# Squares of three norms moved from ScalarE to GpSimd in a two-layer convolution and pooling trunk

**Profiler page.** How to read it: one execution, slowest core, us unless ns; L and a number is a source line. 1 busy time by engine, 2 the same in 40 slices (tenths; PEclk the granted TensorE clock), 3 DMA queues, 4 the chain that set the end, 5 groups by cost and what they waited for, 6 DMA issues and landing times.

```text
span 1442.2 us, 23868 instructions; the slowest of 8 cores (1418.7 to 1442.2 us)
## 1 busy us (share of the span) xinstructions
PE 1295.4 (90%) x8312; PEld 726.1 (50%) x8312; DVE 766.8 (53%) x1231; ACT 538.6 (37%) x985; POOL 66.3 (5%) x97
## 2 busy tenths in 40 slices
PE   1599797568999999999999989789999999999996
PEld 0245565233555555555555545455555555555552
DVE  1267363474675544344444566777544444445767
ACT  2254377666564321111111667787211111113343
POOL 0000000002220000000000000000000000000000
PEclk9699899688999999999999999899999999999998
DMA  7873776791000403937340003042140401200222
GB/s 143 183 169 48 133 137 113 115 164 30 1 1 1 88 1 60 179 63 123 61 83 4 1 10 79 1 89 55 34 88 1 67 1 23 44 1 1 44 96 95
DMA packets 58193, 94.86 MB, mean 66 GB/s; under 512 B 20448, under 2 KB 50272, under 8 KB 51168
## 3 DMA queue, kind: packets, MB, share of 16 engines
q0 software_dynamic: 17104, 67.69, 27.0%
q1 hardware_dynamic: 40976, 25.65, 7.3%
HBM read 144.11 MB, written 8.39 MB: 106 GB/s over the span
## 4 chain that ended last, share of the span: by engine, by line
PE 74%; DMA 9%; ACT 5%; DVE 4%; issue 4%; SPq 2%; POOL 0%; DVEq 0%; ACTq 0%; POOLq 0%
PE ps L809 20%; PE ps L798 20%; PE ps L824 19%; PE ps L784 4%; DMA sb<-x 3%; DMA sb<-sb 3%; DMA sb<-adaw 2%; PE ps L737 2%; PE ps L756 2%; PE ps L753 2%; SPq L531 2%; PE ps L770 1%; DMA sb<-w 1%; ACT sb L967 1%; DVE sb L1193 1%
## 5 line engine op out<-in xcount | busy, mean ns | idle before, releaser
L1193 DVE SCALAR_TENSOR_TENSOR sb<-ps,sb 128x416 f32<-128x416 f32 (+2 forms) x560 | 347.7, 638 | 40.1 <-PE ps L784 16.6
L798 PE MATMUL ps<-sb 128*128 128x416 bf16 (+2 forms) x1760 | 355.9, 344 | 2.5 <-ACT sb L967 2.1
L809 PE MATMUL ps<-sb 128*128 128x416 bf16 (+2 forms) x1760 | 351.2, 341 | 0.0
L824 PE MATMUL ps<-sb 128*128 128x416 bf16 (+2 forms) x1760 | 346.1, 336 | 5.3 <-DVE sb L1193 3.3
L1187 DVE TENSOR_TENSOR sb<-ps,sb 128x416 bf16<-128x416 f32 (+2 forms) x220 | 128.4, 584 | 410.0 <-PE ps L809 375.4
L999 ACT ACTIVATE sb<-ps 128x416 f32<-128x416 f32 (+2 forms) x220 | 112.1, 510 | 569.3 <-PE ps L798 565.5
L798 PEld LDWEIGHTS ps<-sb 128*128 128x128 bf16 x1760 | 169.5, 97 | 145.3 <-issue 9.0
L809 PEld LDWEIGHTS ps<-sb 128*128 128x128 bf16 x1760 | 168.5, 96 | 143.8 <-issue 1.9
L824 PEld LDWEIGHTS ps<-sb 128*128 128x128 bf16 x1760 | 168.8, 97 | 140.0 <-issue 10.1
L917 ACT ACTIVATE sb<-sb 128x416 bf16<-128x416 f32 (+5 forms) x240 | 121.0, 538 | 109.0 <-DVE sb L1193 46.7
L967 ACT ACTIVATE sb<-sb 128x416 bf16<-128x416 f32 (+2 forms) x120 | 86.0, 731 | 49.6 <-DVE sb L1117 49.4
(11 more groups left out here) (68 smaller groups left out, 746.5 us busy)
## 6 DMA issues: line engine op xcount, KB each, us to landing
sb<-adaw POOLq DMA_DIRECT2D x24, 1024.0 KB, 10.7
sb<-wg POOLq DMA_DIRECT2D x8, 1024.0 KB, 9.3
sb<-wu POOLq DMA_DIRECT2D x8, 1024.0 KB, 14.2
sb<-wd POOLq DMA_DIRECT2D x8, 1024.0 KB, 18.5
sb<-x SPq DMA_DIRECT2D x4, 1664.0 KB, 18.3
sb<-w POOLq DMA_DIRECT2D x6, 1024.0 KB, 15.5
y<-sb SPq DMA_DIRECT2D x3, 1664.0 KB, 6.7
sb<-sb SPq DMA_DIRECT2D x48, 65.5 KB, 3.1
```

The source lines that it names most:

```text
L798: m = e.matmul(cols(pair_banks(s)[0], n), ring[slot_of(L, p)][0][:, kc, fi * 128:(fi + 1) * 128], uv(k, j, kc), start=kc == 0, stop=kc == ...
L809: m = e.matmul(cols(pair_banks(s)[1], n), ring[slot_of(L, p)][1][:, kc, fi * 128:(fi + 1) * 128], uv(k, j, kc), start=kc == 0, stop=kc == ...
L824: m = e.matmul(bank_of(s)[:, :n], ring[slot_of(L, p)][2][:, fi, do * 128:(do + 1) * 128], z[:, fi, :n], start=fi == 0, stop=fi == nf - 1)
L1193: e.scalar_tensor_tensor(xv(k, j, c), cols(bank_of(s), n), gate, xv(k, j, c), ALU.mult, ALU.add).then_inc(dve_x.sem, 1)
```

**Old kernel.**

- time, median of 3 runs: 1447.0 us
- span of the profiled execution: 1442.2 us (slowest of 8 cores, 1418.7 to 1442.2 us)
- TensorE (PE) busy: 1295.4 us, 90%
- VectorE (DVE) busy: 766.8 us, 53%
- ScalarE (ACT) busy: 538.6 us, 37%
- GpSimd (POOL) busy: 66.3 us, 5%, 97 instructions
- squares on ScalarE, L917: x240, 121.0 us, 538 ns mean
- mean subtraction on GpSimd, L634: x24, 26.3 us, 1097 ns mean
- TensorE busy, 264 to 281 us: 6.45 of 17 us, granted clock 0.60
- TensorE busy, 324 to 341 us: 10.96 of 17 us, granted clock 0.80
- TensorE busy, 350 to 420 us: 68.51 of 70 us

**Task.**

```python
def rms_norm(x, g):
    y = xf * lax.rsqrt(jnp.mean(xf * xf, axis=-1, keepdims=True) + EPS)
    return y * g

def layer_norm(x, g, b):
    mu = jnp.mean(xf, axis=-1, keepdims=True)
    var = jnp.mean(jnp.square(xf - mu), axis=-1, keepdims=True)
    return (xf - mu) * lax.rsqrt(var + EPS) * g + b

def conformer_conv(h, ...):
    a, g = jnp.split(h @ w1 + b1, 2, axis=-1)
    u = depthwise_causal_conv(a * jax.nn.sigmoid(g), w_dw) + b_dw   # width 31
    u = jax.nn.silu(layer_norm(u, ln_g, ln_b))
    return u @ w2 + b2

def swiglu_ffn(h, w_gate, w_up, w_down):
    return (jax.nn.silu(h @ w_gate) * (h @ w_up)) @ w_down

for i in range(2):
    h = modulate(rms_norm(x, norm_mix_g[i]), sh_m, sc_m)
    y = conformer_conv(h, ...) if i == 0 else multiscale_pool(h, ...)
    x = x + (1.0 + g_m)[:, None, :] * y
    h = modulate(rms_norm(x, norm_ffn_g[i]), sh_f, sc_f)
    x = x + (1.0 + g_f)[:, None, :] * swiglu_ffn(h, ...)
return rms_norm(x, final_g)
```

**Modification.** The `sq` steps of a3, pm and f1 (120 of the 240 squares) are executed by GpSimd as an elementwise product of the chunk with itself, in GpSimd's walk of the same list; they have a semaphore of their own. The list itself, the buffers, the waits in front of each square and the squares of a1, f0 and fin are as before.

```diff
--- before.py
+++ after.py
@@ -131,6 +131,9 @@
 
 
 AFTER = 0.25
+
+
+SQ_POOL = ("a3", "pm", "f1")
 
 
 EARLY = [("pw1", 0, 0), ("pw1", 1, 0)]
@@ -424,7 +427,8 @@
         pe_out = Ev(sem("pe_out"), OUT)
         pe_q = Ev(sem("pe_q"), of("q"))
         act_csil = Ev(sem("act_csil"), [0])
-        act_sq = Ev(sem("act_sq"), of("sq"))
+        act_sq = Ev(sem("act_sq"), [s for s in of("sq") if s[1] not in SQ_POOL])
+        pool_sq = Ev(sem("pool_sq"), [s for s in of("sq") if s[1] in SQ_POOL])
         act_mean = Ev(sem("act_mean"), TILES)
         act_rt = Ev(sem("act_rt"), of("rt"))
         act_tb = Ev(sem("act_tb"), TBS)
@@ -455,6 +459,10 @@
 
         def ring_need(L, p):
             return 16 * RING_SLOT[:RING.index((L, p)) + 1].count(slot_of(L, p))
+
+        def squared(k, j, c):
+            s = ("sq", k, j, c)
+            return (pool_sq.sem, pool_sq.at[s]) if k in SQ_POOL else (act_sq.sem, act_sq.at[s])
 
         def sq_buf(k, j):
             if (k, j) == ("a3", 0):
@@ -633,6 +641,29 @@
                     e.wait_ge(act_tb.sem, act_tb.at[TBS[i - 2]])
                     e.tensor_tensor(cols(TB[i % 2], n), uv("a3", j, c), cols(MEAN, n), ALU.subtract).then_inc(pool_cen.sem, 1)
 
+                def square(s):
+                    _, k, j, c = s
+                    n = ncols(k, j)
+                    if c == 0:
+                        same = [t for t in STS if sq_buf(*t[1:]) is sq_buf(k, j)]
+                        i = same.index(("st", k, j))
+                        if i:
+                            e.wait_ge(pe_stat.sem, pe_stat.at[same[i - 1]])
+                        if k == "a3" and j == 0:
+                            e.wait_ge(dve_cm.sem, dve_cm.at["cm", NCH - 1, 3])
+                        if k == "a3" and j == 1:
+                            e.wait_ge(pe_out.sem, pe_out.at["conv", NCH - 1, NG - 1, 1])
+                        if k == "pm" and j == 0:
+                            e.wait_ge(pe_out.sem, pe_out.at["dn", 0, NP - 3, NTL - 1, NCH - 1])
+                    if k == "a3":
+                        e.wait_ge(d_v[c % 3], up_need(c, 1 if c >= 6 and j >= 3 else 0))
+                    if k == "pm":
+                        e.wait_ge(dve_x.sem, dve_x.at["dn", 0, NP - 1, j, c])
+                    if k == "f1":
+                        e.wait_ge(dve_x.sem, dve_x.at["mix", j, c])
+                    src = uv(k, j, c) if k == "a3" else xv(k, j, c)
+                    e.tensor_tensor(cols(sq_buf(k, j)[:, c], n), src, src, ALU.mult).then_inc(pool_sq.sem, 1)
+
                 ada(2)
                 ada(3)
                 e.wait_ge(d_x[0], 16)
@@ -655,6 +686,8 @@
                         weights(s[1], s[2])
                     elif s[0] == "ln" and s[1] >= 2:
                         centred(s)
+                    elif s[0] == "sq" and s[1] in SQ_POOL:
+                        square(s)
                     elif s[0] == "pool":
                         e.wait_ge(pe_out.sem, pe_out.at["dn", 0, NP - 3, NTL - 1, NCH - 1])
                         e.dma_start(out=PW, in_=pw_d.rearrange("p (g k c) -> p g k c", g=4, k=2)).then_inc(d_pw, 16)
@@ -729,11 +762,11 @@
                     if k == "a3":
                         bank_free(("var", k, j))
                         for c in range(NCH):
-                            e.wait_ge(act_sq.sem, act_sq.at["sq", k, j, c])
+                            e.wait_ge(*squared(k, j, c))
                             e.matmul(cols(bank_of(s), n), ONESD, uv(k, j, c), start=c == 0, stop=c == NCH - 1)
                     bank = bank_of(("var", k, j) if k == "a3" else s)
                     for c in range(NCH):
-                        e.wait_ge(act_sq.sem, act_sq.at["sq", k, j, c])
+                        e.wait_ge(*squared(k, j, c))
                         m = e.matmul(bank[:, :n], ONESD, sq_buf(k, j)[:, c, :n], start=c == 0, stop=c == NCH - 1)
                     m.then_inc(pe_stat.sem, 1)
 
@@ -895,26 +928,13 @@
                             e.wait_ge(pe_stat.sem, pe_stat.at[same[i - 1]])
                         if k == "a1":
                             e.wait_ge(d_x[j], 16)
-                        if k == "a3" and j == 0:
-                            e.wait_ge(dve_cm.sem, dve_cm.at["cm", NCH - 1, 3])
-                        if k == "a3" and j == 1:
-                            e.wait_ge(pe_out.sem, pe_out.at["conv", NCH - 1, NG - 1, 1])
                         if k == "f0" and j == 0:
                             e.wait_ge(pe_pw1.sem, pe_pw1.at["pw1", NCH - 1, NTL - 1])
-                        if k == "pm" and j == 0:
-                            e.wait_ge(pe_out.sem, pe_out.at["dn", 0, NP - 3, NTL - 1, NCH - 1])
-                    if k == "a3":
-                        e.wait_ge(d_v[c % 3], up_need(c, 1 if c >= 6 and j >= 3 else 0))
                     if k == "f0":
                         e.wait_ge(dve_x.sem, dve_x.at["pw2", j, c])
-                    if k == "pm":
-                        e.wait_ge(dve_x.sem, dve_x.at["dn", 0, NP - 1, j, c])
-                    if k == "f1":
-                        e.wait_ge(dve_x.sem, dve_x.at["mix", j, c])
                     if k == "fin":
                         e.wait_ge(dve_x.sem, dve_x.at["dn", 1, NP - 1, j, c])
-                    src = uv(k, j, c) if k == "a3" else xv(k, j, c)
-                    e.activation(cols(sq_buf(k, j)[:, c], n), src, AF.Square).then_inc(act_sq.sem, 1)
+                    e.activation(cols(sq_buf(k, j)[:, c], n), xv(k, j, c), AF.Square).then_inc(act_sq.sem, 1)
 
                 def root(s):
                     _, k, j = s
@@ -1026,7 +1046,7 @@
                 e.activation(CSIL, pv("c", 0, 8), AF.Silu).then_inc(act_csil.sem, 1)
                 e.wait_ge(dve_const.sem, 3)
                 for s in ALL:
-                    if s[0] == "sq":
+                    if s[0] == "sq" and s[1] not in SQ_POOL:
                         square(s)
                     elif s[0] == "rt":
                         root(s)
```

**Predicted.** TensorE was taken to bound most of the kernel, with GpSimd's queue order deciding behind the convolution. Queue delay 26 us, tile 3's squares 4 us, less 6 us in the mixer, plus 1 us for the clock: 1472 us, range 1456 to 1488 us.

**Effect.** New time over old: 1.031, so slower.

The change makes the kernel slower: 1491.05 us (median of 4 runs, 1488.81 to 1492.63) against 1446.46 and 1447.0 us, a ratio of 1.031 with a 95% interval of 1.0294 to 1.0326, so about 45 us (0.031 x 1447 = 44.9). Whatever the kernel, some executions run with a lower clock on a part of the chip and take some per cent longer; all times and ratios here are from the others. Timed again beside the first four experiments, the kernel before took 1441.39 to 1443.83 us. Against these times the change costs 48 us, so the 45 us are known to some 3 us.

What follows compares the result with a forecast made beforehand.

Steps and rivals of the forecast that it cites:

- main cause: Behind the convolution: tile 1's eight squares wait behind GpSimd's second weight step, delaying the pointwise matmuls from 281 to 307 us, 26 us.
- ScalarE's relief in the mixer: Pooling mixer: TensorE waits 18.8 us for normalised chunks; ScalarE without the squares may give back a third, 6 us.
- tile 3's squares: Tile 2's LayerNorm: GpSimd already paces the chain; some four squares of tile 3 between its subtractions add about 4 us.
- the clock: After the longer pause of TensorE: a slower clock adds 1 us.
- slack from tile 3 on: LayerNorm from tile 3 on: there is slack, so no cost was counted for squares there.
- The way out that it named: GpSimd's long wait shortens as weight and store traffic shift: delay 12 us, mixer gives back 15 us, time 1444 us.

Runs made afterwards that it cites:

- the first four experiments: Against the kernel after: weight step behind tile 1's squares, 1.0115; those on ScalarE, 1.0116; only those on GpSimd, 1.0175; only mixer's and second feed-forward's on GpSimd, 1.003.

**Why the prediction was wrong.**

The forecast was a slowdown of 25 us, to 1472 us and at most 1488 us; the slowdown came, and was 45 us, to 1491 us. Its main cause, squares held in GpSimd's queue, was named rightly. What it had wrong lies behind that: one term had the wrong sign (ScalarE's relief in the mixer), one was put at nothing (tile 4's squares), two were too small (tile 3's squares, the clock), and the squares of tile 2 were left out. Stretches are named by their times in the kernel before, and how much longer one got is the mean of the eight cores.

**The main cause, which it named.** GpSimd's queue held the eight LayerNorm squares of tile 1 behind a weight load that waited for the convolution's stores. GpSimd stood still for 34.00 us after the change, and TensorE 39.91 us. The forecast put 26 us on this, with the squares from 296 us on and the pointwise matmuls at 307 us. With those eight squares alone on GpSimd the kernel got 25 us slower (ratio 1.0175, 1.0153 to 1.0197); with the weight load put behind them in the list, and all 120 squares still on GpSimd, 28 of the 45 us came back (ratio 1.0115, 1.0096 to 1.0133); with only those eight back on ScalarE the ratio was 1.0116. Three runs agree that the place in the queue is worth 25 to 28 us. The engine's speed is worth nothing there: the stretch from 262 to 281 us was 0.1 us longer than before once the load no longer stood ahead. That the size came out near 26 us is in part luck, for its pieces were off both ways. The load went out at 299.55 us on the slowest core and not, as on the slowest before, at 294.36 us, and the pointwise matmuls began at 311.08 us. A square was priced too high, at 0.94 to 1.34 us from a subtraction that writes float32; eight ran in 6.73 us. And of the 29.8 us that the stretch grew with those eight squares alone on GpSimd, the next 60 us gave 1.6 us back; a wait of 6.76 us for other weights vanished there.

**The step that failed most: ScalarE's relief in the mixer.** The forecast took 6 us off, as a third of TensorE's 18.8 us of waiting for ScalarE's normalised chunks. But ScalarE was only the last link of that wait. Ahead of it stood VectorE, which scales the chunk first. So it stood in the kernel before, core 7, 880 to 1000 us (L967 is ScalarE's normalising, L1117 VectorE's scaling, L838 TensorE):

```profile
PE ps L838 <- ACT sb L967: 11.5, 9, 5.1
ACT sb L967 <- DVE sb L1117: 11.5, 19, 2.3
```

The squares of the mixer's and the second feed-forward's norm alone on GpSimd cost 4.3 us (ratio 1.003, 1.0015 to 1.0045), and TensorE's wait for those chunks did not fall: on core 7, in the mixer's densest stretch, it was 11.5 us before and is 13.8 us after (L987 is now ScalarE's normalising, L1137 VectorE's scaling, L871 TensorE):

```profile
ACT sb L987 <- DVE sb L1137: 24.3, 32, 3.5
...
PE ps L871 <- ACT sb L987: 13.8, 8, 5.2
```

ScalarE itself waits 24.3 us for VectorE there, 11.5 us before. VectorE's scaling took 697 ns and not 583 ns beside GpSimd's squares, 56 x 114 ns = 6.4 us more on a busy engine. When GpSimd made products that nobody read, and the squares stayed on ScalarE, the scaling rose to 643 ns and the stage by 1.6 us; so the slowdown is shown as a cause of a part of the 4.6 to 4.9 us. The rest is open: the other half of the slowdown, the later squares, or TensorE's clock, which fell from 0.96 to 0.93 in this stretch. The step was wrong by about 11 us (-6 against +4.9).

**The second step that failed: slack from tile 3 on.** Tile 4's squares stand between tile 3's mean subtractions on GpSimd. The forecast put them at nothing, as having slack, and gave no reason; TensorE had been busy 68.51 of 70 us there. They cost 4.3 us in the stage (4.1 us with the squares of tiles 3 and 4 alone on GpSimd). VectorE waits in order for GpSimd's subtraction, and behind that wait stand the updates that free TensorE's banks. In the timeline after, L1164 is VectorE's product of the LayerNorm, L1213 the update, L857 TensorE's matmuls:

```profile
413.73 1.18 DVE L1164 TENSOR_TENSOR sb<-sb 128x416 f32<-128x416 f32 x1 [1.11 <-POOL sb L642]
414.43 1.29 POOL L642 TENSOR_TENSOR sb<-sb 128x416 f32<-128x416 bf16 x1
414.84 1.18 DVE L1213 SCALAR_TENSOR_TENSOR sb<-ps,sb 128x416 f32<-128x416 f32 x2
...
415.62 0.84 PE L857 MATMUL ps<-sb 128*128 128x400 bf16 x4 [1.86 <-DVE sb L1213]
```

The product, which takes 0.59 us alone, takes 1.18 us here beside a square, and TensorE waits 1.86 us for the update behind it. A busy TensorE was no proof of slack: its work hung on the same queue.

**The term that was mis-sized: tile 3's squares.** The forecast was 4 us for GpSimd's pace in tile 2's LayerNorm, from some four squares between the subtractions. Eight stand there. With tiles 3 and 4 alone on GpSimd the stretch from 320 to 342 us grew by 5.1 us, and the whole change made it 5.4 us longer than tile 1's squares alone did (14.6 less 9.2). The mechanism was right: where GpSimd had been nearly full, a chunk takes 2.09 us and not 1.51 us.

**The term that was left out: tile 2's squares.** The forecast has none for them. Five run back to back on GpSimd beside VectorE's LayerNorm of tile 1, and one VectorE instruction of 0.58 us stood for 4.86 us until the last of them was done; TensorE then waited 5.66 us for VectorE (core 7; 5.1 to 5.8 us on all eight). The stretch from 281 to 320 us is 4.4 us longer than with tile 1's squares alone on GpSimd. With only tile 1's squares back on ScalarE, four cores have such an instruction, of 3.3 to 7.7 us; on them the stretch from 281 to 342 us took 67.4 to 72.2 us, on the other four 64.6 to 66.0 us. Tile 2's squares were not put on GpSimd alone, so this rests on the traces and not on a run of its own.

**The term for the clock** was 1 us, behind the longer pause. There it had the wrong sign: the 48 pointwise matmuls behind the pause took 8.98 us and not 10.90 us (core 7). Elsewhere it was too small. In tile 2's LayerNorm the granted clock fell from 0.79 to 0.68, and TensorE was busy 15.95 us where the same matmuls had taken 12.23 us; over the whole kernel it was busy 7.3 us longer in the mean of the cores. How much of this lay on the path, and is not already in the sizes above, was not separated.

**The sum of what was measured.** In the profiled executions, as means over the cores, tile 1's squares alone brought 28.2 us between 262 and 342 us (29.8 - 10.8 + 9.2), tile 2's 4.4 us, tile 3's 5.4 us, tile 4's 4.3 us and the mixer 4.9 us. These make 47.2 us of the 51.4 us by which these executions differ; the rest is spread, and 2.8 us of it lie between 400 and 880 us, where the experiments scatter from -2.0 to +1.3 us. The timed ratio, of the slowest cores, gives 45 us. The forecast had 26 + 4 + 0 - 6 = 24 us, and 1 us for the clock.

**The way out that it named** (the long wait shortens because traffic shifts) did not occur: GpSimd's wait was 31.7 to 34.0 us on the eight cores after, and 25.2 to 33.6 us before.

**What to carry to other kernels.**

Before work is given to an engine that also issues loads, read what stands ahead of it in that engine's list, and how long that waits: here eight squares of 0.84 us each cost 25 to 28 us, and moving one weight load behind them gave it back. Ask also what its instructions do to its neighbours when they run back to back: five squares held one VectorE instruction for 4.86 us. A wait is shortened only by the engine that sets its pace, so follow it one link further than the engine that the row names; the row named ScalarE, the pace was VectorE's. An idle engine is not free while its instructions slow a busy neighbour, and a busy TensorE does not show that the engines that free its banks have slack.

**What the runs showed of the hardware.**

GpSimd slows VectorE, and by form. Of the rows in tile 2's LayerNorm after, the product of two SBUF operands (L1164, 0.59 us when alone) takes 1.18 us in all eight rows where it starts beside a square. The update with one operand in PSUM (L1213) keeps its 0.64 us, here beside GpSimd's subtraction of 371.09 us; of the 600 updates on the eight cores that ran beside GpSimd's arithmetic none took over 0.66 us:

```profile
370.40 1.18 DVE L1164 TENSOR_TENSOR sb<-sb 128x416 f32<-128x416 f32 x1 [0.91 <-POOL sb L642]
371.50 0.64 DVE L1213 SCALAR_TENSOR_TENSOR sb<-ps,sb 128x416 f32<-128x416 f32 x1
372.49 1.18 DVE L1164 TENSOR_TENSOR sb<-sb 128x416 f32<-128x416 f32 x1 [0.35 <-POOL sb L642]
```

The page "SBUF — State Buffer" of the Trainium skill, section "Who interferes with whom", has that split: a VectorE instruction with two SBUF inputs contends with a GpSimd instruction that reads SBUF, and one with at most one SBUF input outside the two-port modes does not. The trace agrees in both cases. The same page of the Trainium skill, section "SBUF: two separate sides", says that the instruction that starts first has the shared ports for its whole length and that the other blocks. The trace agrees for a single square. The square of 370.25 us ends at 371.13 us, and the product that began at 370.40 us ends at 371.58 us, which is 0.45 us later, a little less than its 0.59 us alone.

In a burst the rows do not go by who started first. The VectorE subtraction of 321.82 us began 0.18 us ahead of the first of five squares that ran back to back, and it ended at 326.68 us, 0.46 us behind the last of them; GpSimd kept its 0.84 us for each square. On seven of the eight cores VectorE's row begins first, and on all eight it ends behind the fifth square.

GpSimd's square of 416 bfloat16 columns comes every 0.84 us when nothing holds it (6.73 us for eight), and its mean subtraction, which writes float32, takes 0.95 us in the quiet stretches and 1.30 us in the chain with VectorE.
